# Feed-forward begin: ScalarE's order of weight rounding, copies, taps and gate activations

## What was changed

ScalarE's instructions at the seam are reordered; none is added or taken away. Block 0 is rounded before pair 2's gate copy, block 1 right behind that copy and before the gate taps, block 2 behind the value copy and before the four roundings of `t1`, block 3 alone behind them. The value taps of pair 2 move ahead of the two silu activations. The wait on `w_used`, which frees the slot for blocks 0 and 1, comes first.

```diff
             t3_hi(3)
+            act.wait_ge(w_used, t0 + PLAIN - 1)
+            up_block(0)
             evac(2, 0)
+            up_block(1)
             taps(2, 0)
-            act.wait_ge(w_used, t0 + PLAIN - 1)
-            for n in range(2):
-                up_block(n)
             evac(2, 1)
+            up_block(2)
             for k in range(4):
                 act.wait_ge(sem("t_sum"), t_base(L) + 4 * k + 1)
                 round_piece(k, 4, ahi[:, k, halves[1]])
-            for n in range(2, 4):
-                up_block(n)
+            up_block(3)
+            taps(2, 1)
             for s in range(2):
                 silu(2, s)
-            taps(2, 1)
             for k in range(4):
                 act.wait_ge(sem("t_lo"), t_count(L, "t1", k))
```

## What the kernel has to compute

```python
def conv_ffn(h, w_up, conv_w, conv_b, w_down):
    u = causal_dwconv(h @ w_up, conv_w, conv_b)      # width 3, along the positions
    g, val = jnp.split(u, 2, axis=-1)
    return (jax.nn.silu(g) * val) @ w_down

def rms_norm(x, g):
    xf = x.astype(jnp.float32)
    y = xf * lax.rsqrt(jnp.mean(xf * xf, axis=-1, keepdims=True) + EPS)
    return (y * g.astype(jnp.float32)).astype(x.dtype)

h = h + conv_ffn(rms_norm(h, f_norm_g[layer]), f_w_up[layer], f_conv_w[layer], f_conv_b[layer], f_w_down[layer])
```

## Where the time went without the edit

| | |
|---|---|
| time, median of 3 runs | 2258.22 us (2253.53 to 2261.56) |
| the profiled execution | 2255.15 us, span 2253.4 us |
| granted TensorE clock, mean | 0.994 |
| TensorE matmul busy | 2200.1 us, 98% |
| VectorE busy | 1430.1 us, 63% |
| ScalarE busy | 971.1 us, 43% |
| GpSimd busy | 1137.4 us, 50% |

### Profiler output for the unedited kernel

The page is one execution under the profiler, slowest core; times in us unless marked ns, Lnnn a source line. Parts: engine busy times, 40 slices in busy tenths (PEclk is TensorE's granted clock), DMA queues, the critical chain, the costliest instruction groups (busy, mean ns, idle before and its releaser), DMA issues. The chain is left out here.

```text
span 2253.4 us, 29138 instructions
## 1 busy us (share of the span) xinstructions
PE 2200.1 (98%) x10189; PEld 1802.5 (80%) x10189; DVE 1430.1 (63%) x2100; ACT 971.1 (43%) x1735; POOL 1137.4 (50%) x767
## 2 busy tenths in 40 slices
PE   9999999999999999999999999999999999999998
PEld 7786777888788888888888878878778888888886
DVE  6956565248866666787651115673797666669855
ACT  5535555224544544544431114451454544444443
POOL 2314334333677777655634332214257777765542
PEclk9999999999999999999999999999999999999999
DMA  5100000312123232674321110003023232248332
GB/s 184 47 19 1 1 0 29 122 38 80 71 89 122 89 122 89 207 250 114 98 103 56 47 47 29 26 34 119 19 89 122 89 116 95 104 153 296 102 98 94
DMA packets 66593, 203.36 MB, mean 90 GB/s; under 512 B 7392, under 2 KB 7520, under 8 KB 63392
## 3 DMA queue, kind: packets, MB, share of 16 engines
q1 hardware_dynamic: 63584, 187.19, 24.3%
q10 hardware_dynamic: 2880, 14.49, 1.7%
HBM read 152.89 MB, written 48.76 MB: 89 GB/s over the span
## 5 line engine op out<-in xcount | busy, mean ns | idle before, releaser
L596 POOL TENSOR_TENSOR whi<-stage,cons 128x1024 fp32r<-128x1024 f32 x60 | 117.9, 1964 | 540.9 <-PE ps L884 336.3
L882 PE MATMUL ps<-ahi,whi 128*128 128x512 f32 x896 | 368.0, 411 | 5.9 <-DVE alo L854 1.8
L884 PE MATMUL ps<-ahi,wlo 128*128 128x512 f32 x896 | 350.1, 391 | 0.0
L883 PE MATMUL ps<-alo,whi 128*128 128x512 f32 x896 | 349.8, 390 | 0.0
L674 POOL TENSOR_TENSOR wlo<-stage,whi 128x512 fp32r<-128x512 f32 x152 | 205.1, 1360 | 143.4 <-ACT whi L1135 143.4
L674 POOL TENSOR_TENSOR wlo<-A,whi 128x512 fp32r<-128x512 f32 x132 | 187.3, 1423 | 167.1 <-ACT whi L1147 167.1
L949 PE MATMUL ps<-ahi,whi 128*128 128x512 f32 x608 | 237.3, 390 | 4.5 <-ACT upv L1105 4.5
L1001 PE MATMUL ps<-x_hi,whi 128*128 128x512 f32 x616 | 240.7, 391 | 0.0
L1005 PE MATMUL ps<-x_hi,wlo 128*128 128x512 f32 x616 | 239.7, 389 | 0.0
L1003 PE MATMUL ps<-x_lo,whi 128*128 128x512 f32 x616 | 239.7, 389 | 0.0
L951 PE MATMUL ps<-alo,whi 128*128 128x512 f32 x608 | 237.2, 390 | 0.0
(11 more groups left out here) (338 smaller groups left out, 4657.0 us busy)
## 6 DMA issues: line engine op xcount, KB each, us to landing
stage<-in_wt SPq DMA_DIRECT2D x140, 512.0 KB, 4.1
hops<-hs SPq DMA_DIRECT2D x20, 1792.0 KB, 6.6
x_late<-hops SPq DMA_DIRECT2D x122, 256.0 KB, 2.7
A<-in_wt SPq DMA_DIRECT2D x88, 256.0 KB, 6.4
x_early<-hops SPq DMA_DIRECT2D x32, 256.0 KB, 5.1
hT<-in_xt SPq DMA_DIRECT2D x16, 256.0 KB, 6.6
hT<-in_xt ACTq DMA_DIRECT2D x8, 512.0 KB, 7.9
spill<-hT ACTq DMA_DIRECT2D x1, 4096.0 KB, 12.7
```

What stands on the lines that cost most here:

```text
L596: nc.gpsimd.tensor_tensor(whi[:, slot, :], stage[:, st, :], one_col.to_broadcast([P, 1024]), ALU.mult).then_inc(w_hi, 1)
L882: nc.tensor.matmul(bank, hi, rhs_k[0][:, tok], start=k_first, stop=False)
L883: nc.tensor.matmul(bank, hi, rhs_k[1][:, tok], start=False, stop=False)
L884: return nc.tensor.matmul(bank, lo, rhs_k[0][:, tok], start=False, stop=k_last)
```

## Expected

TensorE was taken to bound the kernel; 4.5 us saved before product 0 would return before product 5, and VectorE's chain add about 0.3 us per layer, about 0.5 us in total: 2258.5 us, range 2253.5 to 2262.5.

## On the chip

The edit hardly moved the run time (+0.37%).

The changed kernel took 2265.78 us (median of 20 runs, 2259.74 to 2269.8) against 2256.45 us before (median of 20 runs, 2252.0 to 2261.56). The ratio is 1.0037, 95% interval 1.0028 to 1.0045: slower by about 8.3 us (6.3 to 10.2), where a time within 0.3% was forecast with 90%. The two medians alone lie 9.3 us apart.

A forecast was written before the change was run, and what follows sets the result against it.

The forecast's parts named there:

- the first stop goes, and its 4.5 us come back: TensorE's seam stops: the wait before product 0 nearly vanishes, 4.5 us off over both layers, and returns before product 5.
- The step that failed: VectorE's chain at the seam: +3.0 us on the six low parts, 3.0 us back on t1's, about +0.3 us per layer.
- The second term: VectorE's four low parts of t1 mostly escape GpSimd's block work: 3.0 us back per layer.
- The first: About four of VectorE's six low parts at the seam fall beside GpSimd: 4 x 0.76 = +3.0 us per layer.
- The price of 0.76 us: Extra time of one VectorE low part beside GpSimd at the seam: 1.38 us each instead of 0.62.
- The rival named for slower: VectorE's six low parts all stretched, t1's still stretched: +4.6 us per layer, 2267.4 us; slower by over 0.3% given 5%.

## Review

### Why the prediction was wrong

**The main cause.** The kernel became 8.3 us slower because GpSimd, released 2.4 us earlier by ScalarE, ran beside the six low parts that open VectorE's unbroken chain at the seam. That lengthened the chain, at whose end TensorE's product 5 starts, by 1.38 us in each of two layers, 2.8 us. And with the first stop gone, the low clock no longer fell early, where the wait before product 5 absorbs it: TensorE stood still for 3.9 us before product 5 in both layers and ran at 1.2 GHz behind it, 4.0 us in the profile. With GpSimd's first low part held until the six low parts were done, and all else as changed, the ratio to the kernel before was 1.0002 (0.9991 to 1.0012). With the stop before product 5 filled with matmuls it was 1.0012 (1.0002 to 1.0022), instead of 1.0037.

**Right: the first stop goes, and its 4.5 us come back.** It was forecast that product 5 follows VectorE's second mix, the addition it waits for at the end of the chain, whose order did not change. In the profile after it starts at 585.93 us, right behind a mix that ends at 585.83. The 4.5 us before product 0 are gone and nothing of them reached the end. The place was forecast less well: they were to come back in the wait before product 5 alone, but 4.2 us came back as waits for VectorE's slower low parts before products 1 and 3. The forecast took the first stop to end with GpSimd's low part at 568.66 us, where the list of waits names ScalarE's value copy. The low part is the right one: product 0 started 0.15 us behind it, and with GpSimd held back 0.14 us (570.38, then 570.52 us).

**The step that failed: what a VectorE instruction costs beside GpSimd.** It was forecast that four of VectorE's six low parts fall beside GpSimd at 0.76 us more each, +3.0 us, and that the four low parts of the activation sums called t1, later in the chain, escape, -3.0 us. By these terms nothing is left; the forecast put +0.3 us per layer without a term for it. The timing was right: GpSimd started 1.13 us behind the first of the six, and four were caught. The second term was right too (-3.02 us). The first was +4.40 us, or 1.10 us each: the four caught start 1.70 us apart, the others 0.60. The price of 0.76 us came from the mean of t1's four in the kernel before, 1.38 us, and GpSimd left that stretch before its end: its work there ended at 574.70 us, and the last of the four ran until 575.86. Taken singly, these four took 1.50, 1.78, 1.78 and 0.68 us, so the full price stood in the trace of before. The chain grew by 1.38 us per layer, 2.8 in all, where 0.5 was forecast. The Trainium skill ("SBUF — State Buffer", section "SBUF: two separate sides") calls the port pair of VectorE and GpSimd "an exclusive lock, not a bandwidth split" for a VectorE operation with two SBUF inputs. The traces agree as to which operations are slowed: these low parts have two SBUF inputs and go from 0.60 to 1.70 us, while the taps, with one of their tensors in PSUM, stay at 0.75 us beside GpSimd, and the first mix, a tensor_tensor like the low parts but with one input in PSUM, at 0.67 us.

**Missing: what a longer stop does to the clock.** The forecast let TensorE wait longer before product 5 as if waiting were free. In the kernel after the stop is 3.9 us, the clock behind it 0.59 in the first layer and 0.50, then 0.78, in the second, and the fourth mix, which waits for product 5, came 1.56 and 2.48 us later. It is not only the length that counts, but where the low clock falls. The profiles of before, of the kernel with GpSimd held, of the filled kernel before and of the kernel with value taps and silu alone swapped have eight seams with a first stop of 2.1 to 2.6 us. In six of them the clock fell behind that stop (0.57 to 0.70 in the 4 us behind it); where the second stop was left unfilled, it then shrank to 1.7 us and absorbed the loss. In the kernel after no first stop is left to do this. Over all runs the mean granted clock is 0.9903 after (20 runs), 0.9920 before (35 runs) and 0.9932 with the stop filled (12 runs). That mean counts absorbed stretches as well, so it does not price the loss: at the same mean of 0.990 the kernel before took 2258.5 to 2259.7 us and the kernel after 2265.8. The Trainium skill ("TensorE: Matmul & The Clock Gate", "What's actually happening") gives the clock two states, half and full; the trace agrees, with matmuls of 512 columns 0.43 us apart in one stretch and 0.23 in the other.

**The rival named for slower.** It said that all six are stretched and those of t1 stay so, 2267.4 us, with a chance of 5%. The time, 2265.78 us, came near it by luck: four were caught, those of t1 did escape, and the clock made up the rest.

**What stays open.** The terms at the seams sum to 2.8 + 4.0 = 6.8 us in the pair of profiles, which lie 9.0 us apart; that is inside the 6.3 to 10.2 us of the runs. The other 2.2 us of that pair lie outside the seams. The clock also falls in other stages, at other places from one profile to the next, and whether the change bears on that wasn't tried. Nor is it settled how often the clock falls behind a stop of 3.3 us: it did in one profile and not in another. Of the changed kernel one profile was taken, so its two seams are all that show the clock behind its stops.

### What to carry to other kernels

When a wait vanishes, follow the chain that ends the next wait: if another engine works there without a gap, the gain only moves. Price a neighbour's interference by single instructions at full overlap, not by the mean of a group that is partly free: a narrow window of the timeline shows them. A stop of a few microseconds on TensorE can have a second price in the clock behind it, so two short stops with slack after the first can be cheaper than one long one.

### What the runs showed of the hardware

A low clock costs only where no slack follows. At the second seam of the kernel before the clock fell to 0.60 behind a stop of 2.36 us; the next stop shrank to 1.71 us, and product 5 started right behind VectorE's mix all the same. Behind a stop of 3.9 us, with nothing to absorb it, the low clock cost 1.56 and 2.48 us. Matmuls whose result nobody reads, put into that stop, kept the clock at 1.00 there and gained 5.6 us in the changed kernel. In the kernel before, 13 of them in its stop of 3.3 us gained nothing (ratio 1.0, 0.9989 to 1.001): in the profile they delayed product 5 where the clock had fallen behind the first stop.

Beside GpSimd a VectorE tensor_tensor of 128x512 with both inputs in SBUF started every 1.70 us instead of every 0.60. GpSimd's own instructions of that size went from 1.3 to between 1.46 and 1.74 us.
